# Weight units moved in pairs: one 2 MB transfer with rows of 16 KB for two 1 MB transfers with rows of 8 KB

## The edit

From the first V unit to the third from the end, units n and n + 1 (n even) are one transfer of 2 MB into the places n % 8 and n % 8 + 1. The host lays these units out in a second tensor so that the 16 KB of a partition lie together. A pair's load is issued when TensorE is through with unit n - 7, and its one semaphore count is that of the first place: whoever waits for unit n or n + 1 waits for the pair. There are 87 pairs (units 98 to 271); the last two units stay as they were.

```diff
+PAIR_FROM = UNIT_OF["V", 0, 0] + UNIT_OF["V", 0, 0] % 2
+PAIR_END = len(UNITS) - 2
+def paired(n):
+    return PAIR_FROM <= n < PAIR_END
+def landings():
+    count, out = [0] * PLACES, []
+    for n in range(len(UNITS)):
+        at = (n - n % 2 if paired(n) else n) % PLACES
+        if not (paired(n) and n % 2):
+            count[at] += 16
+        out.append((at, count[at]))
+    return out
+LANDED = landings()
 def wait_landed(engine, landed, last_landed, hf):
     if hf == 2 * len(UNITS) - 1:
         engine.wait_ge(last_landed, 16)
     else:
-        engine.wait_ge(landed[hf // 2 % PLACES], 16 * (hf // 2 // PLACES + 1))
+        at, value = LANDED[hf // 2]
+        engine.wait_ge(landed[at], value)
...
+            def load_pair(n):
+                sp.wait_ge(half_done, 2 * (n + 1 - PLACES) + 2)
+                sp.dma_start(raw[:, n % PLACES:n % PLACES + 2, :, :], w_pairs[(n - PAIR_FROM) // 2, :, :, :, :])\
+                    .then_inc(landed[n % PLACES], 16)
...
             for n in range(2, len(UNITS)):
-                load_unit(n)
+                if paired(n) and n % 2 == 0:
+                    load_pair(n)
+                elif not paired(n):
+                    load_unit(n)
...
+    units = weight_units(a["w_in"][0], a["w_o"][0], a["w1"][0], a["w2"][0])
+    first = SHARED_OF[UNITS[PAIR_FROM]]
+    pairs = units[first:-2].reshape(-1, 2, P, 2, HALF).transpose(0, 2, 1, 3, 4)
...
+        "w_pairs": np.ascontiguousarray(pairs),
```

More of the change, by code:

```diff
@@ L246, in wait_landed, with build @@
     else:
-        engine.wait_ge(landed[hf // 2 % PLACES], 16 * (hf // 2 // PLACES + 1))
-def build(nc, x_own_in, x_pre_in, w, w_vs, wa1, wa2, params, st_conv, s0, masks, lev_mask, eye, fold_in, y, gla_p, gla_s, tails):
+        at, value = LANDED[hf // 2]
+        engine.wait_ge(landed[at], value)
+def build(nc, x_own_in, x_pre_in, w, w_pairs, w_vs, wa1, wa2, params, st_conv, s0, masks, lev_mask, eye, fold_in, y, gla_p, gla_s, tails):
     with ExitStack() as ctx:
@@ L1581 @@
     a = {name: np.asarray(v) for name, v in inputs.items()}
+    units = weight_units(a["w_in"][0], a["w_o"][0], a["w1"][0], a["w2"][0])
+    first = SHARED_OF[UNITS[PAIR_FROM]]
+    pairs = units[first:-2].reshape(-1, 2, P, 2, HALF).transpose(0, 2, 1, 3, 4)
     shared = {
-        "w": weight_units(a["w_in"][0], a["w_o"][0], a["w1"][0], a["w2"][0]),
+        "w": units,
+        "w_pairs": np.ascontiguousarray(pairs),
         "wa1": np.ascontiguousarray(a["w_in"][0][:, WA:WA + RANK].reshape(KT, P, RANK).transpose(1, 0, 2)),
@@ L1607 @@
     nc = _bacc.Bacc("TRN2", target_bir_lowering=False, num_devices=NCORES)
-    order = ["x_own", "x_pre", "w", "w_vs", "wa1", "wa2", "params", "st_conv", "s0", "masks", "lev_mask", "eye", "fold"]
+    order = ["x_own", "x_pre", "w", "w_pairs", "w_vs", "wa1", "wa2", "params", "st_conv", "s0", "masks", "lev_mask", "eye", "fold"]
     args = [nc.dram_tensor(f"in_{n}", maps[0][n].shape, F32, kind="ExternalInput").ap() for n in order]
```

## The program it belongs to

```python
D_MODEL = 2048; D_FF = 4 * D_MODEL
def token_mixer(u, conv_state, gla_state, n_lead, w_in, conv_w, w_a2, b_a2, gn_w, w_o):
    proj = u @ w_in
    cb, cc, cx, q, k, v, g, a1, ga, gb = jnp.split(proj, idx, axis=-1)
    conv_out, conv_new = short_conv(cc * cx, conv_state, conv_w)
    y_a = cb * conv_out
    gk = jax.nn.log_sigmoid((a1 @ w_a2 + b_a2).astype(jnp.float32)) / GATE_NORM
    o, gla_new = gla_sequence(heads(q, GLA_DK) * (GLA_DK ** -0.5), heads(k, GLA_DK),
                              heads(v, GLA_DV), heads(gk, GLA_DK), gla_state, n_lead)
    o = o * lax.rsqrt(jnp.mean(jnp.square(o), axis=-1, keepdims=True) + EPS) * gn_w.astype(jnp.float32)
    ...
    m = jax.nn.sigmoid(ga) * y_a + jax.nn.sigmoid(gb) * y_b
    return m @ w_o, conv_new, gla_new
...
        h = layer_norm(ALPHA * h + mix, ln1_w[l], ln1_b[l])
        f = jnp.square(jax.nn.relu(h @ w1[l])) @ w2[l]
        h = layer_norm(ALPHA * h + f, ln2_w[l], ln2_b[l])
```

## The kernel as it stood

| what | value |
|---|---|
| time, median of 3 | 929.7 us (928.95 to 932.26) |
| profiled execution: time / span of its slowest core | 930.8 us / 929.0 us |
| spans of the 8 cores | 916.7 to 929.0 us |
| TensorE matmul, busy | 815.8 us (88%) |
| VectorE, busy | 653.2 us (70%) |
| ScalarE, busy | 567.4 us (61%) |
| DMA of the core, over the span | 295.78 MB, mean 318 GB/s |
| chain that ended last, by engine | DMA 36%, PE 33%, VectorE 18%, ScalarE 8% |
| low part of a half unit (line 1077), VectorE | 1220 ns, 468 times |
| high part of a half unit (line 853), ScalarE | 1050 ns, 468 times |

### Profiler output for the unedited kernel

One profiled execution on the slowest core, in us unless ns is written; L12 is line 12 of the kernel. 1 busy time (PEld: TensorE's weight loads), 2 busy tenths in 40 slices (PEclk: granted clock), 3 DMA queues, 4 the chain that ended last, 5 costly groups with the idle time before them and its releaser, 6 DMA issues.

```text
span 929.0 us, 9753 instructions; the slowest of 8 cores (916.7 to 929.0 us)
## 1 busy us (share of the span) xinstructions
PE 815.8 (88%) x3502; PEld 511.7 (55%) x3502; DVE 653.2 (70%) x774; ACT 567.4 (61%) x677; POOL 50.8 (5%) x95
## 2 busy tenths in 40 slices
PE   6979898799999999899988869889888878888885
PEld 4646776587886856354555446445445434343442
DVE  5379499778879778787898767665555556555555
ACT  1478886956768878574777645555555545544442
POOL 3000000000000000010130001001111000000000
PEclk9989999899999999797999989999999999999998
DMA  8999898989999999999999999999999999999991
GB/s 270 345 344 328 275 293 285 314 282 302 307 314 323 338 346 333 299 304 317 327 327 344 344 332 339 345 341 332 345 341 344 333 342 343 337 337 345 344 331 43
DMA packets 42816, 295.78 MB, mean 318 GB/s; under 512 B 4901, under 2 KB 5686, under 8 KB 7824
## 3 DMA queue, kind: packets, MB, share of 16 engines
q1 hardware_dynamic: 41248, 290.24, 93.8%
q0 software_dynamic: 1520, 4.92, 1.6%
HBM read 292.45 MB, written 2.69 MB: 318 GB/s over the span
## 4 chain that ended last, share of the span: by engine, by line
DMA 36%; PE 33%; DVE 18%; ACT 8%; issue 4%; SPq 1%; ACTq 0%; DVEq 0%
DMA raw<-in_w 36%; DVE w_lo L1077 13%; PE dbank L598 8%; PE dbank L599 8%; ACT w_hi L853 4%; PE tbank L716 2%; PE dbank L656 2%; PE dbank L595 2%; PE dbank L657 2%; PE dbank L658 2%; PE g L695 1%; PE g L802 1%; PE g L698 1%; ACT y_all L1011 1%; PE g L693 1%
## 5 line engine op out<-in xcount | busy, mean ns | idle before, releaser
L1077 DVE TENSOR_TENSOR w_lo<-raw,w_hi 128x1024 fp32r<-128x1024 f32 x468 | 547.8, 1220 | 226.2 <-ACT w_hi L853 223.1
L853 ACT ACTIVATE w_hi<-raw 128x1024 fp32r<-128x1024 f32 x468 | 466.4, 1050 | 226.6 <-DMA raw<-in_w 170.3
L598 PE MATMUL dbank<-w_hi,act_s 128*102 128x512 f32 x576 | 247.7, 430 | 20.7 <-DVE w_lo L1077 20.1
L599 PE MATMUL dbank<-w_lo,act_s 128*102 128x512 f32 x576 | 233.2, 405 | 0.0
L598 PEld LDWEIGHTS dbank<-w_hi,act_s 128*102 128x102 f32 x576 | 98.8, 172 | 88.1 <-DVE w_lo L1077 36.4
L598 PE MATMUL dbank<-w_hi,big 128*102 128x512 f32 (+1 forms) x256 | 111.1, 434 | 28.6 <-DVE w_lo L1077 28.3
L599 PEld LDWEIGHTS dbank<-w_lo,act_s 128*102 128x102 f32 x576 | 99.4, 173 | 32.4 <-issue 3.3
L599 PE MATMUL dbank<-w_lo,big 128*102 128x512 f32 (+1 forms) x256 | 102.1, 399 | 0.0
L598 PEld LDWEIGHTS dbank<-w_hi,big 128*102 128x102 f32 (+1 forms) x256 | 43.0, 168 | 84.7 <-DVE w_lo L1077 52.5
L595 PE MATMUL dbank<-raw,act_s 128*102 128x512 f32 x192 | 87.0, 597 | 0.2 <-DMA raw<-in_w 0.2
L595 PE MATMUL dbank<-raw,big 128*102 128x512 f32 x128 | 57.5, 592 | 0.0
(11 more groups left out here) (248 smaller groups left out, 584.4 us busy)
## 6 DMA issues: line engine op xcount, KB each, us to landing
raw<-in_w SPq DMA_DIRECT2D x271, 1024.0 KB, 17.3
raw<-in_w_vs SPq DMA_DIRECT2D x2, 1024.0 KB, 8.6
z<-in_s POOLq DMA_DIRECT2D x4, 512.0 KB, 12.5
out_gla_s<-z POOLq DMA_DIRECT2D x4, 512.0 KB, 9.4
x_pre<-in_x_pre SPq DMA_DIRECT2D x4, 480.0 KB, 9.7
raw<-in_w SPq DMA_DIRECT2D x2, 512.0 KB, 17.6
x_own<-in_x_own SPq DMA_DIRECT2D x1, 304.0 KB, 2.8
out_y<-on SPq DMA_DIRECT2D x4, 72.0 KB, 1.7
```

Of the source, the lines that this page charges most:

```text
L598: nc.tensor.matmul(bank[0:n, :], tokens[:, kt, :], hi[:, cols], start=first, stop=False)
L599: ins = nc.tensor.matmul(bank[0:n, :], tokens[:, kt, :], lo[:, cols], start=False, stop=last)
L853: nc.scalar.activation(w_hi[:, p % PARTS, :], raw[:, n % PLACES, half, :], ACT.Copy).then_inc(hi_ready, 1)
L1077: tt(w_lo[:, n % PLACES, half, :], raw[:, n % PLACES, half, :], w_hi[:, p % PARTS, :].bitcast(F32), ALU.subtract)\
```

## A guess before measuring

It took the kernel to be bound by weight transfers from about 480 us on. With -3 us for closing packets and +1 us for the end, it forecast 928 us, range 919 to 938 us.

## On the chip

Run time went up by 0.62%.

The kernel with the pairs is slower: 936.1 us median (5 runs, 934.5 to 939.1) against 930.8 us for the kernel before (6 runs, 929.0 to 932.3), a ratio of 1.0062 with a 95% interval of 1.0039 to 1.0085. (A ratio comes with an interval of its own and need not be the quotient of the two medians.) The profiled execution took 934.8 us, its slowest core 933.0 us.

What follows compares the result with a forecast made beforehand.

Steps and rivals of the forecast that it cites:

- bound by its transfers from about 480 us on: From about 480 us: DMA engines busy 0.99 to 1.00 at 339 to 340 GB/s, while TensorE, VectorE and ScalarE have idle time.
- 16.4 us of transfers, or 2.7 pairs, stay in the queue: Ring of 8 places: turns in 24.7 us, about 8.3 us from a pair's landing to release, 16.4 us left; no cost.
- The way to be slower that it named as the strongest: 340 to 480 us, TensorE crowded: later release costs 5% of 140 us, plus 1.5 us at the end; 938 us, slower 0.24.
- 3 us off: Load queue: 87 fewer closing packets save 3 us per tenth of a 0.34 us mean packet, if the engines set the rate.
- 1 us on for the end: End of the kernel: a pair's four half units reach VectorE together, about one unit later, mostly caught up; +1 us.

## Looking back

### Why the prediction was wrong

The main cause: with pairs the ring of 8 places acts as 4 places of 2 MB, since a place waits for its neighbour both before it is loaded again and after it has landed. Between about 340 and 560 us TensorE gives places back late at times (attention work, the statistics of the layer norm). The longest that the queue of loads then waited for a place was 14.1 us before and 17.2 us with the pairs (medians over the cores), and a load in this stretch was under way for 14.6 us before. So the reserve of loads is used up and the DMA engines stand idle, from 340 to 680 us for 8.0 us and not 2.7 us. The loads need 339.9 us for what lies between the 98th and the 200th MB, where they needed 334.3 us.

That the two waits make the loss, and not the larger transfer, is shown. With 1 MB transfers and both waits the same loads took 339.7 us, and the kernel 935.7 us where the kernel before took 932.2 us on the same chip. With only the release late, the loads took 335.9 us and the kernel 0.9992 of the time before (0.9966 to 1.0017); with only the landing joint, 333.9 us and 0.9998 (0.9975 to 1.0021). The longest wait for a place was 14.7 us and 14.2 us in these two, close to the 14.1 us before, and 16.3 us with both. The idle time of the DMA engines, however, grew by 3.2 us with the late release alone, by 1.3 us with the joint landing alone and by 5.2 us with both: each half has its part, and a cost of up to 0.2% of either alone is not excluded. How large a reserve the stalls need was not measured by itself.

Point by point:

- The prediction said that the kernel is bound by its transfers from about 480 us on, and that only faster bytes or a queue that runs dry matter. That held: the loss goes with DMA idleness (the DMA share from 540 to 560 us fell from 1.00 to 0.89 as a mean over the cores).
- It said that 16.4 us of transfers, or 2.7 pairs, stay in the queue, so that it should not run dry. This is the step that failed. As a median from 480 to 900 us the size was right, as a pair was under way for 16.0 us. But the engines keep pace with the loads there, and the loss arises before. From 340 to 560 us a load was under way for 14.6 us and not 19.5 us before the change, which by the prediction's own working leaves 11.5 us (an estimate: 14.6 less the 3.1 us of a unit). Nor does a median say anything of a stall, where places come free late and in twos: the longest wait for a place rose to 17.2 us. TensorE's one wait for the layer-norm statistics took 5.8 us before and 6.3 us after on core 0; before, no DMA idleness followed. In place of this term's zero the runs showed +5.6 us.
- The way to be slower that it named as the strongest was that units released one later cost 5% of the 140 us from 340 to 480 us, which with 1.5 us at the end gave 938 us. It came nearer in size. Its cause was half of the true one: a kernel in which only the release came later took 0.9992 of the time before. Of the 5.3 us by which the DMA engines idled longer, about half lies in its stretch; most of the rest lies between 540 and 580 us, outside it.
- It took 3 us off because half of the small packets that close a load go, if each costs a tenth of a mean packet. That term was too large: in the traces such a packet took 9 ns, so 87 of them on each DMA engine are 0.8 us. A gain exists, at -1.1 us from 200 to 270 MB and 342.6 against 340.4 GB/s, but these packets are not its source. With 2 MB transfers and rows of 8 KB they are halved just the same, and the loads ran at 338.1 GB/s, slower than the 340.2 GB/s of 1 MB transfers on that chip. The rows of 16 KB carry it.
- It put 1 us on for the end. That was not seen; from 270 MB to the end it took 40.5 us after and 41.4 us before.

With the pairs begun only at unit 162, whose load is issued at 556.7 us on core 0, behind the stalls, the kernel took 0.9973 of the time before (0.9951 to 0.9996): what is left of the change there is the small gain.

The Trainium skill, in "SBUF — State Buffer", section "The DMA setup-cost knee (why "@ 1 MiB" ≠ asymptote)", advises to coalesce into the largest single transfer one can. Here, with several loads in flight, it did not pay: 2 MB transfers with rows of 8 KB ran at 338.1 GB/s and 1 MB transfers at 340.2 GB/s on the same chip. In "HBM Reference", section "Specifications (TRN2)", the skill gives about 358 GB/s as the effective rate of a core. The 340 to 344 GB/s of the late stretch lie 4 to 5% under it. By that figure larger rows could win no more than this (an estimate); they won about 0.5%.

### What to carry to other kernels

A larger transfer into a ring also makes the ring coarser: count places in transfers, at the release and at the landing, and look at the longest wait for a place, in the stretch where the engines stall, rather than at the median time under way. A queue that is full enough on average says nothing of the stalls. If larger rows raise the rate, use them where loads are the only limit, and keep the fine grain where the engines stall.

### What had not been expected of the hardware

TensorE's granted clock from 640 to 900 us, a mean of stretches at 2.4 and at 1.2 GHz, was 0.99 of the higher level over the cores before, 0.98 with late release alone, and about 0.94 wherever units reached the engines in pairs (0.94 with joint landing alone, 0.95 with the pairs from unit 162 on). TensorE does the same work there with fewer and longer pauses: from 700 to 760 us it paused for more than 0.3 us 10 and 11 times on cores 0 and 4 before, for 1.6 us at the longest, and 5 times on each with the pairs, for up to 2.2 us. That the pauses bring the clock down is likely but was not tested by itself. The lower clock cost no measurable time there: with the joint landing alone the kernel took 0.9998 of the time before. Transfers of 2 MB with rows of 16 KB moved 0.4 to 0.6% more bytes per second than 1 MB transfers with rows of 8 KB (342.6 against 340.4 GB/s for the pairs; 342.4 with the pairs from unit 162 on, against 340.9 and 341.0 with 1 MB transfers on the same chip).
